# Down projection in two banks of 256 columns, with statistics per bank, and half of the last scaled difference by ScalarE and GpSimd

**Profiler page.** The page is one execution under the profiler, slowest core; times in us unless marked ns, Lnnn a source line. Parts: engine busy times, 40 slices in busy tenths (PEclk is TensorE's granted clock), DMA queues, the critical chain, the costliest instruction groups (busy, mean ns, idle before and its releaser), DMA issues.

```text
span 242.4 us, 2910 instructions; the slowest of 8 cores (239.6 to 242.4 us)
## 1 busy us (share of the span) xinstructions
PE 204.3 (84%) x1160; PEld 105.4 (43%) x1160; DVE 118.2 (49%) x237; ACT 66.5 (27%) x106; POOL 12.4 (5%) x30
## 2 busy tenths in 40 slices
PE   5996999999889698999979997999967867655680
PEld 3364888533586476874453433333322212111120
DVE  0089988789889599999914304100330303000004
ACT  2136127990621633105265241000120201000000
POOL 4020000000010000001520000000000000000000
PEclk9998899999999999999999999799999999999996
DMA  6999999999999999999999999999999999999941
GB/s 170 276 314 351 347 351 351 339 346 341 345 349 339 300 308 341 331 339 339 354 343 347 341 346 345 351 346 331 310 338 299 312 333 341 342 351 345 326 186 43
DMA packets 12029, 77.63 MB, mean 320 GB/s; under 512 B 1488, under 2 KB 1744, under 8 KB 3184
## 3 DMA queue, kind: packets, MB, share of 16 engines
q1 hardware_dynamic: 11808, 77.12, 94.3%
q10 hardware_dynamic: 208, 0.33, 0.4%
HBM read 77.19 MB, written 0.26 MB: 319 GB/s over the span
## 4 chain that ended last, share of the span: by engine, by line
DMA 42%; PE 33%; DVE 17%; ACT 4%; issue 2%; SPq 1%; DVEq 0%
DMA ring<-in_units 30%; PE ps L343 11%; DMA ring<-in_xu 4%; PE ps L325 4%; PE ps L327 4%; PE ps L326 4%; DMA x_room<-in_units 4%; DMA ring<-in_halves 3%; PE ps L467 3%; DVE w_parts L955 2%; PE ps L318 2%; PE ps L451 2%; ACT x_room L758 1%; ACT w_parts L758 1%; DVE powers L912 1%
## 5 line engine op out<-in xcount | busy, mean ns | idle before, releaser
L343 PE MATMUL ps<-ring,x_room 128*64 128x512 f32 x188 | 45.1, 607 | 14.3 <-DMA ring<-in_units 13.7
L325 PE MATMUL ps<-w_parts,x_parts 128*128 128x512 f32 x72 | 29.7, 413 | 5.1 <-DVE w_parts L955 5.1
L343 PEld LDWEIGHTS ps<-ring,x_room 128*64 128x64 f32 x188 | 12.4, 139 | 45.8 <-issue 21.3
L327 PE MATMUL ps<-w_parts,x_parts 128*128 128x512 f32 x72 | 28.7, 399 | 0.0
L326 PE MATMUL ps<-w_parts,x_parts 128*128 128x512 f32 x72 | 28.7, 398 | 0.0
L758 ACT ACTIVATE w_parts<-ring 128x1024 fp32r<-128x1024 f32 (+1 forms) x20 | 20.2, 1016 | 23.5 <-PE ps L327 21.2
L1213 DVE TENSOR_SCALAR x_room<-ps,params 128x64 f32<-128x64 f32 x16 | 4.5, 284 | 43.2 <-PE ps L318 42.8
L955 DVE TENSOR_TENSOR w_parts<-ring,w_parts 128x1024 fp32r<-128x1024 f32 x18 | 21.8, 1223 | 5.4 <-ACT w_parts L758 5.0
L1184 DVE BATCH_NORM_STATS2 small<-ps 128x6 f32<-128x512 f32 x2 | 1.4, 700 | 41.8 <-PE ps L366 32.8
L343 PE MATMUL ps<-ring,xo 128*64 128x512 f32 x96 | 21.5, 596 | 0.0
L325 PEld LDWEIGHTS ps<-w_parts,x_parts 128*128 128x128 f32 x72 | 13.9, 193 | 10.0 <-issue 4.8
(11 more groups left out here) (222 smaller groups left out, 247.7 us busy)
## 6 DMA issues: line engine op xcount, KB each, us to landing
ring<-in_units SPq DMA_DIRECT2D x56, 1024.0 KB, 18.3
x_room<-in_units SPq DMA_DIRECT2D x6, 1024.0 KB, 13.3
u_room<-in_units SPq DMA_DIRECT2D x3, 1024.0 KB, 12.1
ring<-in_xu SPq DMA_DIRECT2D x4, 512.0 KB, 7.9
kv_room<-in_units SPq DMA_DIRECT2D x2, 1024.0 KB, 15.6
ring<-in_halves SPq DMA_DIRECT2D x3, 512.0 KB, 7.9
ring<-in_xT SPq DMA_DIRECT2D x1, 1024.0 KB, 13.2
ring<-in_mem SPq DMA_DIRECT2D x1, 1024.0 KB, 20.7
```

What stands on the lines that cost most here:

```text
L325: pe.matmul(dst, lhs[0], rhs[0], start=start, stop=False)
L327: return pe.matmul(dst, lhs[1], rhs[0], start=False, stop=stop)
L343: last = pe.matmul(ps[h * OWN:(h + 1) * OWN, b, :], rows, w[:, h * HALF:(h + 1) * HALF], start=start, stop=stop)
```

**Starting point.**

| | before |
|---|---|
| median of 3 runs | 247.37 us (246.45 to 252.78) |
| the profiled execution: its time, its span | 244.15 us, 242.4 us (core 5; the cores 239.6 to 242.4) |
| TensorE busy | 204.3 us, 84% |
| VectorE, ScalarE, GpSimd busy | 118.2, 66.5, 12.4 us |
| HBM traffic | 77.63 MB, mean 320 GB/s |
| chain that ended last | DMA 42%, PE 33%, DVE 17%, ACT 4% |

**Computes.**

```python
x = layer_norm(ALPHA * x + merged @ w_out, ln1_g, ln1_b)        # 512 x 1024
hdn = square(relu(x @ w_up + b_up))                             # 512 x 4096
x = layer_norm(ALPHA * x + hdn @ w_down + b_down, ln2_g, ln2_b) # 512 x 1024
# layer_norm: (x - mean) * rsqrt(var + 1e-5) * g + b over 1024 channels
```

**Patch.** The down projection is accumulated in banks 2 and 6, each with 256 columns of the 512, so each matmul of 512 columns becomes two of 256. Bank 6 was the last part's of the up projection, which now uses bank 1 again. The last piece of the weights signals after each bank, and statistics are taken of each bank and joined in one aggregation; the first norm takes its statistics in two pieces too. In the last norm VectorE makes the scaled difference for the first 256 columns; for the others ScalarE writes mean minus row (into SBUF) and GpSimd multiplies by the gain, whose second half is copied with the sign turned. The bias matmul of the down projection, now two, moves from before the first norm's `mix_stats` to after its transposes.

```diff
--- before.py
+++ after.py
@@ -74,6 +74,7 @@
 
 HALF_UNIT = UNIT // 2
 UNDER_WAY = 3
+GAIN_COPIES = 5
 FEW_UNDER_WAY = [*range(FIRST["g2"], FIRST["glub"]), *range(FIRST["up"] + 12, N_UNITS)]
 SPLIT_BUFS = 3
 SPLIT_UNITS = [FIRST["u1"]] + [FIRST["ch"] + i for i in range(4)] + [FIRST["kv"] + i for i in range(4)]
@@ -130,7 +131,7 @@
     c_out cz_ready cz_T conv_read z_ready bq_out bq_T bqT_out bu_done bu_read
     gates_out scores_done neg_max exps_done probs_ready probs_T pT_out o_done o_out
     states_ready y_done y_ready ys_ready gb_out merged m_T mT_out
-    gain_done gain_out ln_stats ln_mixed var_ready sd_ready x1_ready x1_T x1T_out
+    gain_done gain_out cols_done late_out means_out root_ready late_ready ln_stats ln_mixed var_ready sd_ready x1_ready x1_T x1T_out
     hpre_ready h_T relu_act h_ready result_ready
     angles sines bd_ready powers_ready mag_ready zeros_ready marks_ready pick_ready bias_hi bias_ready taps_done quarter_ready alpha_ready mixers_ready c_ready
     dve_chain pool_chain
@@ -237,7 +238,7 @@
         ident, steps = tables[:, 0, :], tables[:, 1, :]
         avg, diff = mixers[:, 0, :], mixers[:, 1, :]
         nmax, rmax, rsum, rinv = (small[:, 2 * i:2 * i + 2] for i in range(4))
-        bn6, mv, mix = small[:, 8:14], small[:, 14:16], small[:, 16:19]
+        bn12, mv, mix = small[:, 50:62], small[:, 14:16], small[:, 16:19]
         ve, sd, ry, rt = (small[:, 20 + i:21 + i] for i in range(4))
         eps = small[:, 24:26]
         quarter = small[:, 26:28]
@@ -258,7 +259,7 @@
         K_BANK, V_BANK, KT_BANK, S_BANK, PT_BANK, O_BANK = (1, 6), (7, 0), (1, 7), 0, 7, 0
         GATE_BANK, YA_BANK, Y_BANK, YC_BANK, GA_BANK, GB_BANK = (6, 5, 5), 2, 3, 4, 5, 1
         MT_BANK, OUT_BANK, GAIN_BANK, LN_BANK, X1T_BANK = 7, 6, (0, 3, 4, 0), (7, 1), 5
-        UP_BANK, HT_BANK, DOWN_BANK = (0, 1, 3, 6), ((7, 5), (4, 0)), 2
+        UP_BANK, HT_BANK, DOWN_BANK = (0, 1, 3, 1), ((7, 5), (4, 0)), (2, 6)
 
         def bank(i):
             return ps[:, i, :]
@@ -339,16 +340,22 @@
 
             def halves(b, rows, w, start, stop):
 
+                if b is DOWN_BANK:
+                    for i in range(2):
+                        for h in range(2):
+                            at = h * HALF + i * HALF // 2
+                            last = pe.matmul(ps[h * OWN:(h + 1) * OWN, b[i], 0:HALF // 2], rows, w[:, at:at + HALF // 2], start=start, stop=stop)
+                    return last
                 for h in range(2):
                     last = pe.matmul(ps[h * OWN:(h + 1) * OWN, b, :], rows, w[:, h * HALF:(h + 1) * HALF], start=start, stop=stop)
                 return last
 
-            def add_rows(b, row, start, stop):
+            def add_rows(b, row, start, stop, cols=slice(0, HALF)):
 
                 g, q = divmod(row // 2, 2)
                 rows = slice(g * GROUP, g * GROUP + BIAS_ROWS)
                 pick = picks[row >= 4][rows, q * P:(q + 1) * P]
-                return pe.matmul(bank(b), pick, biases[rows], start=start, stop=stop)
+                return pe.matmul(ps[:, b, 0:cols.stop - cols.start], pick, biases[rows, cols], start=start, stop=stop)
 
             def stream(name, b, rows, kts, first=0, bias=None, start=True, end=True):
 
@@ -360,12 +367,11 @@
 
                         for i in range(2):
                             pe.wait_ge(last_in[3 + i], 16)
-                            cols = slice(i * HALF // 2, (i + 1) * HALF // 2)
                             w = raw_half(n, 1)[:, i * HALF:(i + 1) * HALF]
                             for h in range(2):
-                                last = pe.matmul(ps[h * OWN:(h + 1) * OWN, b, cols], rows(kt), w[:, h * HALF // 2:(h + 1) * HALF // 2],
-                                                 start=False, stop=i == 1)
-                        last.then_inc(s.unit_used, 1)
+                                last = pe.matmul(ps[h * OWN:(h + 1) * OWN, b[i], 0:HALF // 2], rows(kt), w[:, h * HALF // 2:(h + 1) * HALF // 2],
+                                                 start=False, stop=True)
+                            last.then_inc(s.cols_done, 1)
                         return last
                     if n >= N_UNITS - 2:
                         pe.wait_ge(last_in[kt - kts + 4], 16)
@@ -579,8 +585,6 @@
 
             stream("out", OUT_BANK, lambda kt: tile_of(mT, kt), KD, start=False)
 
-            add_rows(DOWN_BANK, B_DOWN, True, False)
-
             def mix_stats(n):
 
                 pe.wait_ge(s.mixers_ready, 3)
@@ -597,9 +601,12 @@
                 last = transpose(ps[:, X1T_BANK, i * P:(i + 1) * P], x1[:, i * P:(i + 1) * P])
             last.then_inc(s.x1_T, 1)
 
-            pe.matmul(bank(DOWN_BANK), alpha_I[:], x1, start=False, stop=False)
+            for i, b in enumerate(DOWN_BANK):
+                cols = slice(i * HALF // 2, (i + 1) * HALF // 2)
+                add_rows(b, B_DOWN, True, False, cols)
+                pe.matmul(ps[:, b, 0:HALF // 2], alpha_I[:], x1[:, cols], start=False, stop=False)
             pe.wait_ge(s.x1T_out, 1)
-            pe.wait_ge(s.gain_out, 4)
+            pe.wait_ge(s.gain_out, GAIN_COPIES)
 
             def turn_up(p):
 
@@ -747,6 +754,12 @@
             pool.tensor_tensor(diff, ident, avg, ALU.subtract).then_inc(s.mixers_ready, 1)
             pool.memset(eps[:, 0:1], 0.0).then_inc(s.mixers_ready, 1)
             pool.memset(eps[:, 1:2], EPS).then_inc(s.mixers_ready, 1)
+
+
+            late = slice(HALF // 2, HALF)
+            pool.wait_ge(s.gain_out, GAIN_COPIES)
+            pool.wait_ge(s.late_out, 1)
+            pool.tensor_tensor(res[:, late], res[:, late], gains[:, 2, late], ALU.mult).then_inc(s.late_ready, 1)
 
         @block.scalar
         def _(act):
@@ -854,8 +867,11 @@
 
             def gain_copy(i):
                 act.wait_ge(s.gain_done, i + 1)
-                scale = 1.0 if i % 2 else -0.5
-                act.activation(gains[:, i, :], bank(GAIN_BANK[i]), ACT.Copy, scale=scale).then_inc(s.gain_out, 1)
+                scales = (1.0,) if i % 2 else (-0.5,) if i == 0 else (-0.5, 0.5)
+                n = HALF // len(scales)
+                for j, scale in enumerate(scales):
+                    cols = slice(j * n, (j + 1) * n)
+                    act.activation(gains[:, i, cols], ps[:, GAIN_BANK[i], cols], ACT.Copy, scale=scale).then_inc(s.gain_out, 1)
 
             gain_copy(0)
             gain_copy(1)
@@ -897,6 +913,8 @@
                 relu_up(p - 1)
             relu_up(FP - 1)
             sqrt_var(1)
+            act.wait_ge(s.means_out, 2)
+            act.activation(res[:, HALF // 2:], ps[:, DOWN_BANK[1], 0:HALF // 2], ACT.Identity, bias=mix[:, 0:1], scale=-1.0).then_inc(s.late_out, 1)
 
         @block.vector
         def _(dve):
@@ -1179,27 +1197,39 @@
             tt(m2, bank(GA_BANK), m1, ALU.mult)
             dve.tensor_tensor(m0, m0, m2, ALU.add).then_inc(s.merged, 1)
 
-            def norm(n, row, gain, dst, done, pieces):
-
-                link(dve.bn_stats(bn6, row))
-                dve.bn_aggr(mv, bn6).then_inc(s.ln_stats, 1)
+            def stats(i, cols):
+
+                link(dve.bn_stats(bn12[:, 6 * i:6 * i + 6], cols))
+
+            def norm(n, gain, first, store):
+
+                dve.bn_aggr(mv, bn12).then_inc(s.ln_stats, 1)
                 dve.wait_ge(s.ln_mixed, n + 1)
-                link(dve.tensor_copy(mix, ps[:, LN_BANK[n], 0:3]))
+                dve.tensor_copy(mix, ps[:, LN_BANK[n], 0:3]).then_inc(s.means_out, 1)
+                dve.wait_ge(s.means_out, n + 1)
                 dve.scalar_tensor_tensor(ve, mix[:, 2:3], mix[:, 2:3], mix[:, 1:2], ALU.mult, ALU.add).then_inc(s.var_ready, 1)
-                link(dve.scalar_tensor_tensor(dst, row, mix[:, 0:1], gains[:, gain, :], ALU.subtract, ALU.mult))
+                for dst, rows, cols in first:
+                    link(dve.scalar_tensor_tensor(dst, rows, mix[:, 0:1], gains[:, gain, cols], ALU.subtract, ALU.mult))
                 dve.wait_ge(s.var_ready, n + 1)
                 dve.wait_ge(s.sd_ready, n + 1)
                 link(dve.reciprocal(ry, sd))
 
                 link(dve.scalar_tensor_tensor(rt, ry, ry, ve, ALU.mult, ALU.mult))
-                link(dve.scalar_tensor_tensor(ry, rt, -3.0, ry, ALU.add, ALU.mult))
-                for i in range(pieces):
-                    at = slice(i * HALF // pieces, (i + 1) * HALF // pieces)
-                    dve.scalar_tensor_tensor(dst[:, at], dst[:, at], ry, gains[:, gain + 1, at], ALU.mult, ALU.add).then_inc(done, 1)
+                dve.scalar_tensor_tensor(ry, rt, -3.0, ry, ALU.add, ALU.mult).then_inc(s.root_ready, 1)
+                dve.wait_ge(s.root_ready, n + 1)
+                for i, (dst, cols, done) in enumerate(store):
+                    if n and i:
+                        dve.wait_ge(s.late_ready, 1)
+                    dve.scalar_tensor_tensor(dst, dst, ry, gains[:, gain + 1, cols], ALU.mult, ALU.add).then_inc(done, 1)
+
+            def cols_of(i):
```

(12 more changed lines are left out.)

**Effect.** About level: a run takes 0.41% more time than it did.

| | before | after |
|---|---|---|
| median | 246.78 us of 23 runs (lowest 245.22) | 248.15 us of 23 runs (lowest 246.71) |
| ratio of the undisturbed executions | 1 | 1.0041, 95% interval 1.0027 to 1.0055 |
| profiled execution: time, slowest span | 244.15, 242.4 us | 253.99, 252.3 us |
| spans of the cores | 239.6 to 242.4 us | six of 243.8 to 246.9, two of 250.3 and 252.3 us |
| mean granted TensorE clock of the cores | 0.970 to 0.983 | 0.845 to 0.854 |

The change made the kernel slower by 0.4%, about 1.0 us (0.0041 x 247), with an interval from 0.7 to 1.4 us. Both medians hold disturbed executions, which the ratio leaves out, and the profiled execution after is such a one: on its cores 4 and 5 the transfers ran at 269 and 292 GB/s from 100 to 150 us, where the others had 331 to 341.

A forecast was written before the change was run, and what follows sets the result against it. The prediction took DMA of the weights to bound the kernel from about 181 us, leaving only the last norm's tail to shorten: about 0.35 us off 247.37 us, with added TensorE work absorbed, gave 247.0 us, between 245.0 and 248.8.

The forecast's parts named there:

- TensorE later waits 2.06 us for weights, so the delay is absorbed: After the first norm: bias matmuls delay the up projection about 0.5 us, which TensorE's later 2.06 us wait for weights absorbs.
- the end is set by the last weights: From about 181 us: DMA landing the last quarter of the weights sets the end, plus the last norm's serial tail.
- about 0.5 us for the bias matmuls: Between first norm and up projection, where TensorE sets the pace: the bias matmuls add about 0.5 us.
- gain at the end 0.3 to 0.4 us: Tail of the last norm: the second piece, which sets the end, starts 0.3 to 0.4 us earlier.
- Statistics by bank: Last norm: first bank's statistics taken while TensorE fills the second, so everything behind comes 0.3 us earlier.
- The shorter scaled difference: Last norm: halving the 0.74 us scaled difference that delays the reciprocal saves 0.35 us more.
- GpSimd itself was quicker than forecast: Last norm: GpSimd's 256 columns take about 1.0 us, scaled from 547 ns for 128, done near 239.3 us.
- The way to a slower kernel that the prediction named: Later up projection frees ring places 0.5 us later, DMA never recovers, GpSimd slower: 247.9 us; slower by over 2%: chance 0.02.
- the down projection in matmuls of 256 columns is no slower: Down projection: eight matmuls of 256 columns took 1.03 us, four of 512 half of 1.94 us; TensorE stays faster than DMA.

The follow-up runs named there:

- the change again: The changed kernel run again with no edit, beside the kernel before: 244.79 us (10 runs) against 244.84 us (13 runs), ratio 0.9999.

**Why the prediction was right within 2% and wrong about the side.**

**What was forecast.** 247.0 us, about 0.35 us faster than 247.37: 0.3 to 0.4 us gained in the tail of the last norm, and nothing lost, since TensorE's added work would be absorbed by its waits for weights. Measured was a loss of 0.4% (interval 0.27 to 0.55%), about 1.0 us; the time, 248.15 us, lies within the range of 245.0 to 248.8. That it stayed within 2% says little for the working: the gain expected and the loss measured are both far below that.

**The main cause.** The change puts two bias matmuls between the transposes of the first norm and the up projection, and splits the residual matmul around them. Where the trace was taken, TensorE then has no wait left in which to take that back. In the profile after, five of the eight cores wait for no weights from the up projection on; on one of them TensorE is busy without a gap from 174 to 240.4 us at a granted clock of 0.81, and the last weights land about 5 us before it ends. With waits removed on purpose, by transferring half of the up and down weights, the changed kernel took 233.28 us against 230.80 for the kernel before. Moving only the two bias matmuls back into waits of the first norm then cut the mean span by 2.5 us on one die and 1.9 on the other, and the median by 1.05 us. With all weights transferred, in executions whose cores still waited 5.6 to 11.8 us for them, the same change showed no loss: ratio 0.9999 (0.9960 to 1.0038), so at most 0.9 us where TensorE without waits lost 2.5.

**The step "TensorE later waits 2.06 us for weights, so the delay is absorbed" failed**, and with it the premise that the end is set by the last weights. It read the slack from one execution at a granted clock of 0.97 to 0.98, where the waits were 16 to 19 us in all. They are not a property of the kernel: the kernel before waited 13.5 to 14.4 us at a clock near 0.95 and 6.8 to 8.6 near 0.88, and the changed kernel, at 0.85, not at all on five of eight cores. Two of the 23 timed executions of the changed kernel had both clocks at once: cores 6 and 7 at 0.97 took 241.6 to 242.8 us, the other six at 0.84 to 0.85 took 244.0 to 247.0. The median before, 247.37 us, lay 3.2 us above the profiled execution's 244.15, which could have warned that most runs are not like the profiled one. The Trainium skill, "TensorE: Matmul & The Clock Gate", Part 1, tells of a limit of 13/16 of the clock once three cores of a die run dense matmuls; the granted 0.81 of the profile after agrees, but all eight cores ran much of the profile before at 1.00.

**The term "about 0.5 us for the bias matmuls" was sized too small.** From the transposes to the up projection the change took 4.37 us, where the kernel before took 2.75 on cores at the half clock throughout: 1.6 us more. Each bias matmul takes 0.50 us until the next one begins, though it has only 256 columns, and each half of the residual takes 1.16 us, where back to back the two took 1.84 together. To this come 0.23 us for the first norm's statistics in two pieces. And the time at the half clock is longer, which the prediction did not have at all. Over 40 core traces with the bias matmuls in the open, that time was 6.5 to 10.5 us, 8.6 in the mean; over 40 with them hidden or before the norm it was 3.0 to 7.0, 4.6 in the mean. Of it, 3.9 us lay behind the start of the up projection in the first 40 and 1.8 in the others. The 2.1 us between them run up-projection matmuls at half the speed, at a cost of about 1.0 us against full clock (2.1 / 2). In the kernels with half of the weights transferred, the up and down projections took 61.8 us in place of 60.4 to 60.7.

**The step "gain at the end 0.3 to 0.4 us" failed; at full clock the gain was zero.** From TensorE's last eight matmuls to the last two pieces it was 4.46 us before and 4.46 us after. Statistics by bank ended 0.20 us earlier where 0.3 was forecast, since the second bank's still take 0.43 us, and 0.17 of it was left after the joining aggregation. The shorter scaled difference saved 0.27 more. Both were paid back by one operation of VectorE on a single column, which took 0.60 us in place of 0.16, up to the end of GpSimd's multiplication. With the whole scaled difference back on VectorE and GpSimd idle it took 0.16 us again, and the pieces came only 0.08 us later. GpSimd itself was quicker than forecast, 0.72 us for 256 columns and not 1.0. The Trainium skill, "SBUF — State Buffer", Who interferes with whom, says that a VectorE instruction with two inputs in SBUF contends with a GpSimd instruction that reads SBUF. The trace agrees: the operation that began after GpSimd's took 0.60 us, and the one that had begun 0.11 us ahead of it kept its 0.22 us.

**The way to a slower kernel that the prediction named**, 247.9 us, came near the measured time, but not by its mechanism. It had places of the ring freed later and DMA never making that up, with GpSimd slower than scaled. In the profile after, TensorE ended about 5 us behind the last transfer, GpSimd was faster than scaled, and the loss was larger, 2.5 us, with half of the up and down weights not transferred at all.

**Right:** that the down projection in matmuls of 256 columns is no slower: 60.4 us for the up and down projections together, with the bias matmuls hidden and half of the weights transferred, against 60.7 in matmuls of 512.

**Open.** No profile of the kernel before at a clock of 0.85 was had, nor the change with its bias matmuls hidden at that clock, and the clocks of the 23 executions of the kernel before behind the ratio are not on record: that both kernels ran at the same clock there is not shown. Added up, 0.2 + 1.6 us and the longer half clock make more than the 1.0 us measured, so part was probably still absorbed in the kernel before; that was not shown. At a granted 0.81 the tail after took 4.62 to 4.74 us, and there is no tail of the kernel before at that clock to set beside it. Why the half clock lasts longer with these matmuls in the open is not shown either.

**What to carry to other kernels.**

Slack of an engine behind DMA is worth only what it is at the lowest clock that the runs show: compare the profiled time with the median of the runs before counting on waits to absorb added work, and put small matmuls where TensorE waits anyway, not right after an idle stretch, where the half clock then lasted longer too (8.6 against 4.6 us in the mean). An engine that takes over half of an operation must not hold up the next operation of the chain: GpSimd's help for VectorE in a serial tail gained 0.08 us where the halved operation alone promised 0.5.

**What the runs showed of the hardware that was not expected.**

- The granted half clock after the norm lasted one of three lengths: 3.0 to 3.5 us, 6.5 to 7.0 us and 9.5 to 10.5 us, read in steps of 0.5 us, in 25, 33 and 22 of 80 core traces. The short one was never seen with the bias matmuls in the open, the long one never without.
- The kernel before, on one chip, had 0.945 and 0.881 as the mean clocks of its two dies, and 0.936 and 0.910 some 21 minutes later, and took 247.85 and 244.84 us.
- A bias matmul of 8 rows and 256 columns held TensorE for 0.50 us at the half clock (its row says 0.58), as long as the row of one of 512 columns at full clock (0.50 us).
- GpSimd took 0.32 us to add two tiles of 64 columns, 0.55 us to subtract 128 and 0.72 us to multiply 256, so one size should not be scaled in proportion to another.
- VectorE's operation on one column was held up by GpSimd for nearly all of GpSimd's 0.72 us: 0.60 us in place of 0.16, with 0.72 and 0.60 us on all cores of the profile after and of the change again.
